# Hybrid mLSTM + latent-attention block on 8 cores: who copies x's second half out of PSUM, which splits run ahead of the attention branch, and how u2's first low parts are cut

## The chip, the cores and the metric

One Trainium2 chip, all 8 of its cores. Each core computes the output of 128 of the 1024 rows (its "own" rows) and nothing is exchanged between cores: each one computes for itself what its rows need of all 1024. The metric is the device time of the slowest core, in microseconds. A profiled execution shows the engines of each core: PE (TensorE matmul), PEld (its weight loads), DVE (VectorE), ACT (ScalarE), POOL (GpSimd), and SP (SyncE), which here only issues DMAs.

## The reference, cut to what matters

```python
ada = jax.nn.silu(c) @ w_ada[l] + b_ada[l]             # 6 x 1024 values: sh1 sc1 gt1 sh2 sc2 gt2
u = rmsnorm(h, g_mix[l]) * (1.0 + sc1) + sh1           # h = x, 1024 rows x 1024
z = u @ w_in[l]                                        # q, k, v, gates of mLSTM; latents; branch gates
... causal convolution, chunkwise mLSTM -> hm          # own rows: 128 x 512
y_m = hm @ w_branch_m[l]
... latent attention, 8 heads -> oa                    # own rows: 128 x 512
y_a = oa @ w_branch_a[l]
y = jax.nn.sigmoid(gate_m) * y_m + jax.nn.sigmoid(gate_a) * y_a
h = h + gt1 * (y @ w_out[l])
u2 = rmsnorm(h, g_ffn[l]) * (1.0 + sc2) + sh2
g_, up = split(u2 @ w_ffn_in[l])                       # 1024 -> 2 x 2816
h = h + gt2 * ((jax.nn.silu(g_) * up) @ w_ffn_out[l])  # 2816 -> 1024
return rmsnorm(h, g_final)
```

## The kernel before

**Split products.** Every float32 product of weights is done as three matmuls on halves of the operands: a high part (a copy to the type fp32r) and a low part (the value less its high part). `product` issues hi·hi, hi·lo and lo·hi. The weights come as 119 panels of 128 x 1024 (512 KB; six of them smaller). For panel n SP issues the load (`load_panel`), ACT makes the high part (`split_hi`, L169, tile `whi`), DVE the low part (`split_lo`, L176, tile `wlo`), and PE uses both. There are four slots (`SLOTS`) for split panels, so `split_hi(n)` waits until PE has used panel n-4 (`w_used`), and rings of 8 to 12 slots for raw panels, so that a load waits until DVE has made the low part of the panel 8 to 12 before it. The panel numbers of the last part: P_BM 37 to 40 (w_branch_m), P_BA 41 to 44 (w_branch_a), P_OUT 45 to 52 (w_out), P_FI 53 to 96 (w_ffn_in), then 97 to 118 (w_ffn_out).

**Order.** Each engine has its own instruction stream, written out by hand, and waits on semaphores; nothing is scheduled by a tool. An instruction that waits holds up all that stands behind it on its engine.

**The first stage** (`stage_project`) loads x as 8 tiles of 128 rows. A tile is scaled by its rms (`normed(t)` on DVE, L562; tiles 4 and 5 on ACT, L440), transposed by PE into a pair of PSUM banks (`turn(t)`, L750), copied back over x (`turned(t)`, on ACT L412 or on DVE L567), and then ACT applies scale and shift of u per feature block k: `features(k, half)` writes the high part `uhi` (L423) and the full value `conv` (L424) of one half of the rows, and DVE's `u_low` (L583) makes `ulo`. Scale and shift of block k come from `affine(k)`: two sums over a piece of w_ada on DVE (`ada_sums`, L311) and two small operations. Tiles 4 and 6 share a pair of banks (4, 5), tiles 5 and 7 another (6, 7): `turn(6)` must wait for the copy of tile 4, `turn(7)` for that of tile 5. PE multiplies the first half of the rows by block 0 ahead of the transposes of tiles 4 to 7, and then takes (block 1, half 0), (block 0, half 1), (block 1, half 1), and from block 2 on both halves together.

**The mix stage** (`stage_mix`) does the mLSTM and, interleaved, the 8 attention heads. At its end PE transposes hm (`turn_branch(0)`, L210), finishes the last pair of heads (`latent_out(3)`, L1226), and multiplies by the four P_BM panels (`branch_panel(0, j)`); behind panel j=0 come the last heads' outputs (`heads_out`, L1235), which DVE divides to `oa` (L1123), and behind panel j=2 the transpose of oa. ACT and DVE make the high and low part of the transposed branch (`branch_high` L216, `branch_low` L221).

**The tail stage** (`stage_tail`, the same block of instructions, without a barrier between) begins with P_BA's splits, P_BA's panels on PE, the gated sum (`mixed(i)`, L1387 and L1388) and its transposes (`turn_y`, L1481), w_out, the residual, u2 and the feed-forward part. SP issues the loads from panel 50 on only when PE has used the last P_BM panel:

```python
                if n == P_BM + RAW + XRAW + 1:
                    sp.wait_ge(m.w_used, P_BM + 4)
                    sp.dma_start(final[:, :], io.g_final.partition_broadcast(P)).then_inc(tail_landed, 16)
```

u2 is transposed by PE (L1505). Features 0 to 3 are then made on ACT (L1346, L1347), 4 to 7 on DVE (L1439) with a copy on ACT, and DVE's `u_low(a, b)` (L1434) makes the low parts two at a time; PE waits for the pair that a panel needs.

## Time and profile before

| | |
|---|---|
| median of the 2 runs shown | 408.18 us (402.33 and 414.03) |
| profiled execution | 402.93 us |
| its span on the slowest core (core 0) | 401.1 us; the other cores 394.9 to 400.0 |
| PE busy, DVE busy, ACT busy on core 0 | 358.2 (89%), 303.0 (76%), 254.3 (63%) |
| bytes moved on core 0 | 95.64 MB, mean 238 GB/s |

The span is counted on each core from its first to its last instruction; the device time is 1.8 us more than the longest span. All times below count from the start of the core's span. A clock of 1.00 in the rows is TensorE at 2.4 GHz, 0.50 is 1.2 GHz.

### The profile page before, as it was taken

The page shows a single profiled execution, that of the slowest core. Times are in us where ns is not written, and L with a number is a line of the kernel's source. Part 1 is how long each engine was busy: PE and PEld are TensorE (multiplying, and loading weights), DVE is VectorE, ACT ScalarE, POOL GpSimd, SP SyncE. Part 2 cuts the span into 40 slices and gives each one's busy share as a digit, 9 for nine tenths or more (in the row PEclk, how much of TensorE's full clock was granted, in tenths as well). Part 3 has the DMA queues.
Part 4 walks back from the last instruction along what each step waited for, and adds up shares of the span by engine and source line. Part 5 has one row for each costly group of instructions (what it writes and reads, how often), then busy time and mean ns, then how long its engine had stood idle before and what let it go on. Part 6 is the DMA issues. An engine that isn't in the chain of part 4 may idle for free.

```text
span 401.1 us, 5224 instructions; the slowest of 8 cores (394.9 to 401.1 us)
## 1 busy us (share of the span) xinstructions
PE 358.2 (89%) x1878; PEld 302.7 (75%) x1878; DVE 303.0 (76%) x443; ACT 254.3 (63%) x381; POOL 37.8 (9%) x46
## 2 busy tenths in 40 slices
PE   0376999999999999899989999788979999999992
PEld 0355778899999999587877898665858888887882
DVE  1377898988998436994865765539969999998984
ACT  2475757366463346878998725144878888787762
POOL 0129600000020000000014500000000000000000
PEclk9988999999999999999999999899989999999999
DMA  7999379999777926876100339719989999999941
GB/s 186 329 332 332 119 228 327 320 318 300 286 237 251 300 64 191 286 250 241 75 1 0 106 112 301 270 32 268 316 327 281 323 341 335 324 303 350 355 167 53
DMA packets 26636, 95.64 MB, mean 238 GB/s; under 512 B 2865, under 2 KB 2865, under 8 KB 26610
## 3 DMA queue, kind: packets, MB, share of 16 engines
q1 hardware_dynamic: 26610, 95.31, 72.4%
q8 instruction: 15, 0.25, 0.3%
q14 instruction: 11, 0.09, 0.1%
HBM read 94.77 MB, written 0.52 MB: 238 GB/s over the span
## 4 chain that ended last, share of the span: by engine, by line
issue 27%; PE 14%; ACT 5%; DVE 3%; DMA 3%; POOLq 0%; POOL 0%; ACTq 0%; DVEq 0%
DMA ada_late<-in_w_ada 3%; PE ps L1226 2%; PE ps L191 2%; PE ps L1245 2%; PE ps L193 2%; PE ps L192 2%; ACT whi L169 1%; PE ps L1150 1%; DVE wlo L176 1%; DVE ada_late L1079 1%; ACT xraw L966 1%; PE ps L1214 1%; PE ps L1160 1%; ACT prob L989 1%; PE ps L1200 1%
## 5 line engine op out<-in xcount | busy, mean ns | idle before, releaser
L169 ACT ACTIVATE whi<-raw 128x1024 fp32r<-128x1024 f32 (+2 forms) x53 | 54.1, 1034 | 26.2 <-PE ps L193 19.1
L176 DVE TENSOR_TENSOR wlo<-raw,whi 128x1024 fp32r<-128x1024 f32 (+2 forms) x53 | 62.4, 1196 | 8.1 <-ACT whi L169 7.7
L176 DVE TENSOR_TENSOR wlo<-xraw,whi 128x1024 fp32r<-128x1024 f32 x54 | 64.7, 1221 | 4.1 <-ACT whi L169 3.8
L169 ACT ACTIVATE whi<-xraw 128x1024 fp32r<-128x1024 f32 x54 | 56.4, 1059 | 12.4 <-PE ps L193 12.0
L191 PE MATMUL ps<-whi,uhi 128*128 128x296 f32 (+3 forms) x176 | 59.1, 336 | 1.9 <-DVE wlo L176 1.9
L192 PE MATMUL ps<-wlo,uhi 128*128 128x296 f32 (+3 forms) x176 | 58.9, 335 | 0.0
L193 PE MATMUL ps<-whi,ulo 128*128 128x296 f32 (+3 forms) x176 | 58.8, 334 | 0.0
L191 PE MATMUL ps<-uhi,whi 128*128 128x512 f32 (+1 forms) x96 | 35.5, 370 | 2.7 <-DVE ulo L583 2.7
L191 PE MATMUL ps<-whi,u2hi 128*128 128x512 f32 x88 | 36.4, 414 | 1.7 <-DVE u2lo L1434 1.7
L191 PEld LDWEIGHTS ps<-whi,uhi 128*128 128x128 f32 x176 | 33.1, 188 | 4.9 <-DVE wlo L176 3.2
L192 PE MATMUL ps<-wlo,u2hi 128*128 128x512 f32 x88 | 35.4, 403 | 0.0
L193 PE MATMUL ps<-whi,u2lo 128*128 128x512 f32 x88 | 35.4, 402 | 0.0
L192 PE MATMUL ps<-ulo,whi 128*128 128x512 f32 (+1 forms) x96 | 35.1, 366 | 0.0
L193 PE MATMUL ps<-uhi,wlo 128*128 128x512 f32 (+1 forms) x96 | 35.0, 365 | 0.0
L311 DVE SCALAR_TENSOR_TENSOR ada_raw<-ada_raw,csil 128x1024 f32<-128x1024 f32 x28 | 33.3, 1227 | 2.2 <-DMA ada_raw<-in_w_ada 2.2
L193 PEld LDWEIGHTS ps<-whi,ulo 128*128 128x128 f32 x176 | 33.0, 188 | 1.8
L192 PEld LDWEIGHTS ps<-wlo,uhi 128*128 128x128 f32 x176 | 33.1, 188 | 1.6
L750 PE MATMUL ps<-const,arena 128*128 128x128 f32 x64 | 10.6, 332 | 19.9 <-DVE arena L562 16.5
L750 PEld LDWEIGHTS ps<-const,arena 128*128 128x128 f32 x64 | 9.1, 173 | 21.5 <-issue 19.5
L191 PEld LDWEIGHTS ps<-uhi,whi 128*128 128x128 f32 x96 | 18.7, 195 | 7.6 <-issue 3.5
L176 DVE TENSOR_TENSOR wlo<-ada_raw,whi 128x1024 fp32r<-128x1024 f32 x12 | 14.6, 1222 | 12.5 <-ACT whi L169 12.4
L191 PEld LDWEIGHTS ps<-whi,u2hi 128*128 128x128 f32 x88 | 16.9, 192 | 5.9 <-issue 1.9
(275 smaller groups left out, 716.8 us busy)
## 6 DMA issues: line engine op xcount, KB each, us to landing
xraw<-in_panels SPq DMA_DIRECT2D x54, 512.0 KB, 11.4
raw<-in_panels SPq DMA_DIRECT2D x46, 512.0 KB, 9.8
ada_raw<-in_w_ada SPq DMA_DIRECT2D x14, 1024.0 KB, 10.2
gsig<-in_w_ada SPq DMA_DIRECT2D x6, 1024.0 KB, 8.9
ada_raw<-in_panels SPq DMA_DIRECT2D x12, 512.0 KB, 4.6
arena<-in_x SPq DMA_DIRECT2D x4, 1024.0 KB, 15.6
ada_late<-in_w_ada SPq DMA_DIRECT2D x8, 512.0 KB, 4.3
raw<-in_panels SPq DMA_DIRECT2D x4, 384.0 KB, 13.6
```

The costliest lines, as they stand in the source:

```text
L169: act.activation(m.whi[:, n % SLOTS, 0:width(n)], raw(m, n), ACT.Copy).then_inc(m.w_hi, 1)
L176: dve.tensor_tensor(m.wlo[:, n % SLOTS, 0:width(n)], raw(m, n), m.whi[:, n % SLOTS, 0:width(n)], ALU.subtract).then_inc(m.w_lo, 1)
L191: pe.matmul(out, lhs[0], rhs[0], start=start, stop=False)
L192: pe.matmul(out, lhs[0], rhs[1], start=False, stop=False)
L193: return pe.matmul(out, lhs[1], rhs[0], start=False, stop=stop)
L311: ins = dve.scalar_tensor_tensor(out=w, in0=w, scalar=1.0, in1=csil[:, :], op0=ALU.mult, op1=ALU.mult, accum_out=m.ada[:, 2 * n + i:2 * n ...
L750: mm = pe.transpose(banks(m, XT_BANK[t], D)[:, k * P:(k + 1) * P], xs[:, t, k * P:(k + 1) * P], m.ident)
L966: ins = act.activation(dd[:, t % 4, h * P:(h + 1) * P], src[:, h * P:(h + 1) * P], ACT.Exp, bias=a_[:, t, h:h + 1])
L989: act.activation(prob[:, h % 2, :], banks(m, 2 * (h % 2), S), ACT.Exp, bias=nb[:, h:h + 1], scale=SCALE, accum_out=rs[:, h:h + 1]).then_in ...
L1079: dve.scalar_tensor_tensor(out=late[:, n % 2, :], in0=late[:, n % 2, :], scalar=1.0, in1=m.csil[:, :], op0=ALU.mult, op1=ALU.mult, accum_o ...
L1226: mm = pe.matmul(banks(m, 6, 2 * P), m.ckv[:, t, :], pt[:, t, (g % 2) * 2 * P:(g % 2 + 1) * 2 * P], start=t == 0, stop=t == NC - 1)
L1245: mm = pe.matmul(banks(m, 6 + h // 2)[:, (h % 2) * 256:(h % 2) * 256 + VA], st[:, t, h * P:(h + 1) * P], m.vaug[:, t, h, :], start=t == 0, ...
```

## The change

Three parts, all in the order of instructions and in what they wait for; the arithmetic is the same. (1) First stage: of tiles 4 to 7, ACT copied 4 and 6, DVE 5 and 7; now ACT copies 4, 5 and 7 and DVE copies 6. ACT copies tile 4 ahead of `features(1, 0)` and not behind it. ACT's split of panel 1 stands between the copies of 5 and 7. DVE does both sums of w_ada piece 2 together, ahead of the low part of (block 0, half 1), and `affine(3)` ahead of the low part of block 2 as before, but with panel 1's low part one place earlier. (2) The high parts of P_BA and P_BA+1 move on ACT ahead of `branch_high(1)`, their low parts on DVE ahead of `branch_low(1)`, and PE transposes oa behind P_BM's panel j=1, not j=2. (3) u2's first two low parts are made one feature at a time, each as soon as its high part is there, and PE's first panel waits for one at a time; the next pair's moves behind the split of P_FI+1.

```diff
@@ stage_project, scalar: features() @@
-                act.wait_ge(xt_dve, 1 if half + n == 1 else 3)
-                act.wait_ge(xt_act, 3 if half + n == 1 else 5)
+                act.wait_ge(xt_dve, half + n)
+                act.wait_ge(xt_act, 3 * (half + n))
@@ stage_project, scalar @@
+            turned(4)
             features(1, 0)
-            turned(4)
-            turned(6)
+            turned(5)
+            split_hi(act, m, P_KM + 1)
+            turned(7)
             features(0, 1)
             features(1, 1)
-            split_hi(act, m, P_KM + 1)
@@ stage_project, vector @@
             u_low(2, 1, 0, 1)
-            turned(5)
-            turned(7)
-            ada_sums(dve, 2, 0)
+            turned(6)
+            affine(2)
             u_low(3, 0, 1, 1)
-            ada_sums(dve, 2, 1)
-            affine_of(2)
+            low(P_KM + 1, 1)
             u_low(4, 1, 1, 1)
-            low(P_KM + 1, 1)
+            affine(3)
             u_low(5, 2)
-            affine(3)
             affine(4)
@@ stage_project, tensor: turn(t) @@
-                    pe.wait_ge(*((xt_dve, 1), (xt_act, 1), (xt_act, 4), (xt_dve, 2))[t - 4])
+                    pe.wait_ge(*((xt_dve, 1), (xt_act, 1), (xt_act, 4), (xt_act, 5))[t - 4])
@@ stage_mix, scalar @@
             latent_out(AH // 2 - 1)
+            split_hi(act, m, P_BA)
+            split_hi(act, m, P_BA + 1)
             branch_high(act, m, 1)
@@ stage_mix, vector @@
+            split_lo(dve, m, P_BA)
             dve.wait_ge(late_done, 2 * (NADA - EARLY))
...
+            split_lo(dve, m, P_BA + 1)
             branch_low(dve, m, 1)
@@ stage_mix, tensor @@
-                if j == 2:
+                if j == 1:
                     pe.wait_ge(oa_ready, 1)
                     turn_branch(pe, m, 1, m.oa)
@@ stage_tail, vector @@
-                if k % 2:
-                    u_low(k - 5, k - 3)
+                if k < 6:
+                    u_low(k - 4, k - 3)
             split_lo(dve, m, P_FI + 1)
+            u_low(2, 4)
@@ stage_tail, tensor @@
-                            pe.wait_ge(u_lo, j + 1)
+                            pe.wait_ge(u_lo, j + 2 if j else k + 1)
```

In stage_tail the loops that made the splits of P_BA and P_BA+1 leave them out now.

On ACT in the first stage, around the copies (L412) of tiles 4 to 7; L423 and L424 are `features`, L169 the split of a panel. Before:

```order
L440 ACTIVATE arena<-arena,stat 128x1024 x2
L423 ACTIVATE uhi<-arena,aff 128x512
L424 ACTIVATE conv<-arena,aff 128x512
L412 ACTIVATE arena<-ps 128x1024 x2
L423 ACTIVATE uhi<-arena,aff 128x512
L424 ACTIVATE conv<-arena,aff 128x512
L423 ACTIVATE uhi<-arena,aff 128x512
L424 ACTIVATE conv<-arena,aff 128x512
L169 ACTIVATE whi<-raw 128x1024
```

Now:

```order
L440 ACTIVATE arena<-arena,stat 128x1024 x2
L412 ACTIVATE arena<-ps 128x1024
L423 ACTIVATE uhi<-arena,aff 128x512
L424 ACTIVATE conv<-arena,aff 128x512
L412 ACTIVATE arena<-ps 128x1024
L169 ACTIVATE whi<-raw 128x1024
L412 ACTIVATE arena<-ps 128x1024
L423 ACTIVATE uhi<-arena,aff 128x512
L424 ACTIVATE conv<-arena,aff 128x512
```

One copy stands ahead of `features(1, 0)`, one more has come to ACT, and panel 1's split stands ahead of the second half's features.

On DVE in the same place (here L567 and L568 are the copies, L583 and L584 the low parts, L311 the sums over w_ada). Before:

```order
L583 TENSOR_TENSOR ulo<-conv,uhi 128x512
L567 COPY arena<-ps 128x1024 x2
L311 SCALAR_TENSOR_TENSOR gsig,ada<-gsig,csil 128x1024
L583 TENSOR_TENSOR ulo<-conv,uhi 128x512
L311 SCALAR_TENSOR_TENSOR gsig,ada<-gsig,csil 128x1024
L572 TENSOR_TENSOR aff<-ada,cols 128x1
L573 SCALAR_TENSOR_TENSOR aff<-ada,cols 128x1
L583 TENSOR_TENSOR ulo<-conv,uhi 128x512
L176 TENSOR_TENSOR wlo<-raw,whi 128x1024
L583 TENSOR_TENSOR ulo<-conv,uhi 128x1024
```

Now:

```order
L584 TENSOR_TENSOR ulo<-conv,uhi 128x512
L568 COPY arena<-ps 128x1024
L311 SCALAR_TENSOR_TENSOR gsig,ada<-gsig,csil 128x1024 x2
L573 TENSOR_TENSOR aff<-ada,cols 128x1
L574 SCALAR_TENSOR_TENSOR aff<-ada,cols 128x1
L584 TENSOR_TENSOR ulo<-conv,uhi 128x512
L176 TENSOR_TENSOR wlo<-raw,whi 128x1024
L584 TENSOR_TENSOR ulo<-conv,uhi 128x512
L311 SCALAR_TENSOR_TENSOR ada_raw,ada<-ada_raw,csil 128x1024 x2
```

One copy has left DVE, and block 3's sums stand ahead of the low part of block 2 (128x1024), which comes next.

On DVE at the end of the mix stage, from the division to `oa` on. Before:

```order
L1123 TENSOR_TENSOR oa<-ps,rr 128x512
L1126 TENSOR_TENSOR gcol<-ada,cols 128x8
L221 TENSOR_TENSOR blo<-ps,bhi 128x512
L176 TENSOR_TENSOR wlo<-xraw,whi 128x1024
L1397 TENSOR_TENSOR arena<-ps,gsig 128x512
L176 TENSOR_TENSOR wlo<-xraw,whi 128x1024 x2
L1397 TENSOR_TENSOR arena<-ps,gsig 128x512
```

Now:

```order
L1123 TENSOR_TENSOR oa<-ps,rr 128x512
L176 TENSOR_TENSOR wlo<-xraw,whi 128x1024
L1127 TENSOR_TENSOR gcol<-ada,cols 128x8
L176 TENSOR_TENSOR wlo<-xraw,whi 128x1024
L221 TENSOR_TENSOR blo<-ps,bhi 128x512
L1400 TENSOR_TENSOR arena<-ps,gsig 128x512
```

Two panels' low parts stand ahead of the branch's low part and two fewer behind it.

## Rows read from the trace of the kernel before

**Rows 1.** The page's first line.

```profile
span 401.1 us, 5224 instructions; the slowest of 8 cores (394.9 to 401.1 us)
```

**Rows 2.** The view of all cores.

```profile
core 2: 400.0 us, clock 0.980
```

**Rows 3.** Timeline of PE: start, us, instruction, count, idle time before and releaser.

```profile
36.36 2.79 PE L750 MATMUL ps<-const,arena 128*128 128x128 f32 x16 [3.06 <-ACT arena L412]
...
40.23 0.63 PE L191 MATMUL ps<-uhi,whi 128*128 128x512 f32 x1
40.66 0.49 PE L192 MATMUL ps<-ulo,whi 128*128 128x512 f32 x1
...
48.64 0.48 PE L191 MATMUL ps<-uhi,whi 128*128 128x512 f32 x1
...
54.91 0.51 PE L191 MATMUL ps<-uhi,whi 128*128 128x512 f32 x1 [0.42 <-DVE ulo L583]
```

**Rows 4.** Timeline of ACT, the first stage.

```profile
33.79 0.81 ACT L423 ACTIVATE uhi<-arena,aff 128x512 fp32r<-128x512 f32 x1 [1.63 <-DVE aff L573]
...
35.21 1.00 ACT L412 ACTIVATE arena<-ps 128x1024 f32<-128x1024 f32 x1
...
40.50 0.82 ACT L423 ACTIVATE uhi<-arena,aff 128x512 fp32r<-128x512 f32 x1 [2.01 <-DVE arena L567]
```

**Rows 5.** Timeline of DVE, the first stage.

```profile
30.78 1.23 DVE L311 SCALAR_TENSOR_TENSOR ada_raw<-ada_raw,csil 128x1024 f32<-128x1024 f32 x1 [1.40 <-DMA ada_raw<-in_w_ada]
```

**Rows 6.** Busy time by stretch: PE, PEld, DVE, ACT, POOL, clock, DMA share, GB/s.

```profile
30.80:36.20 5.40, 2.14 (x16) 1.72 (x16) 5.25 (x10) 3.77 (x5) 5.07 (x6) 1.00 1.00 307
...
57.00:165.00 108.00, 108.00 (x653) 101.10 (x651) 85.68 (x145) 59.06 (x97) 3.66 (x5) 1.00 0.82 266
```

**Rows 7.** Timeline of PE from the branch to the feed-forward part.

```profile
269.63 0.47 PE L191 MATMUL ps<-whi,bhi 128*128 128x512 f32 x1 [1.58 <-DVE wlo L176]
...
275.46 0.66 PE L1481 MATMUL ps<-const,arena 128*128 128x128 f32 x4 [1.12 <-DVE arena L1388]
...
280.18 0.50 PE L191 MATMUL ps<-whi,yhi 128*128 128x512 f32 x1 [0.48 <-DVE wlo L176]
...
296.94 0.76 PE L191 MATMUL ps<-whi,u2hi 128*128 128x512 f32 x1 [1.71 <-DVE u2lo L1434]
```

**Rows 8.** Timeline of ACT, end of the mix stage.

```profile
266.68 0.60 ACT L216 ACTIVATE bhi<-ps 128x512 fp32r<-128x512 f32 x1 [4.70 <-PE ps L210]
267.17 3.89 ACT L169 ACTIVATE whi<-xraw 128x1024 fp32r<-128x1024 f32 x4
```

**Rows 9.** Timeline of DVE, the same stretch and u2.

```profile
263.45 0.69 DVE L1123 TENSOR_TENSOR oa<-ps,rr 128x512 f32<-128x512 f32 x1 [5.17 <-PE ps L1235]
...
277.56 0.69 DVE L1387 TENSOR_TENSOR arena<-ps,gsig 128x512 f32<-128x512 f32 x1
...
298.11 1.22 DVE L176 TENSOR_TENSOR wlo<-xraw,whi 128x1024 fp32r<-128x1024 f32 x1
```

**Rows 10.** Timeline of SP's DMA issues.

```profile
268.07 0.33 SPq L1306 DMA_DIRECT2D final<-in_g_final  x1
```

**Rows 11.** Busy time by stretch, core 0, columns as in Rows 6.

```profile
298.00:301.00 3.00, 3.00 (x10) 2.31 (x9) 3.00 (x5) 2.50 (x5) 0.00 (x0) 0.62 0.26 102
300.00:388.00 88.00, 88.00 (x387) 70.36 (x386) 81.19 (x84) 71.28 (x84) 0.00 (x0) 1.00 0.96 317
```

**Rows 12.** Busy time by stretch, core 2.

```profile
298.00:304.00 6.00, 5.66 (x23) 4.31 (x24) 6.00 (x8) 4.16 (x5) 0.00 (x0) 1.00 0.48 141
```

**Rows 13.** Core 0's splits on ACT from 300 on: count, ns, first and last start.

```profile
L169 ACT ACTIVATE whi<-xraw x42: 1047/1062/1067, 299.9 to 388.5; 128x1024 fp32r<-128x1024 f32 x42
L169 ACT ACTIVATE whi<-raw x20: 1050/1062/1066, 307.0 to 380.1; 128x1024 fp32r<-128x1024 f32 x20
```

**Rows 14.** Core 2, the raw ring from 300 on: ACT's waits, DMA times.

```profile
  DMA xraw<-in_panels: 1.3, 4
...
DMA to landing us min/median/max: 6.8/12.1/14.7
```

More of the change, by code:

```diff
@@ L1323, in y_high @@
                 act.activation(yhi[:, 4 * i:4 * i + 4, :], kn(banks(m, i), 4), ACT.Copy).then_inc(y_hi, 1)
-            for n in range(P_BM + SLOTS, P_OUT + 5):
+            for n in range(P_BA + 2, P_OUT + 5):
                 split_hi(act, m, n)
@@ L1394, in vector @@
             for i, c in enumerate(HALVES):
-                split_lo(dve, m, P_BA + 2 * i)
+                if i:
+                    split_lo(dve, m, P_BA + 2)
                 dve.wait_ge(m.w_used, P_BM + 2 * i + 2)
                 own.then(dve.tensor_tensor(ym[:, c], banks(m, 2 + i), m.gsig[:, 0:D][:, c], ALU.mult))
-                split_lo(dve, m, P_BA + 2 * i + 1)
+                if i:
+                    split_lo(dve, m, P_BA + 3)
             mixed(0)
```

## The prediction

> **What bounds the kernel now.** First the page's first line and the view of all cores [rows 1, 2]: core 0 is the slowest with 401.1 us, core 2 follows with 400.0. The profiled execution took 402.93 us, 1.83 more than its span; the sum below starts from 402.93. Of the two other runs shown, 402.33 agrees with it and 414.03 does not, so their median of 408.18 is no starting point for a sum of microseconds; I forecast against 402.3 to 402.9.
>
> Then PE's busy time by stretch: from 57 to 165 it is busy 108.00 of 108 us [rows 6]. So a gain made ahead of 57 is carried through the first stage. Next PE's timeline, for its pauses: 3.06 and 0.42 us in the first stage [rows 3], then 1.58, 1.12, 0.48 and 1.71 from the branch to u2 [rows 7]. From 300 to 388 PE is busy all the time again [rows 11]. By PE alone every pause that goes would be gained.
>
> The last view is of the loads, and it changes that. From 299.9 to 388.5 ACT starts 62 splits, one per 1.45 us [rows 13]; that is PE's pace. In the same 88 us the core receives 317 GB/s at a DMA share of 0.96 [rows 11]: 27.9 MB, or 53 panels of 0.524 MB, one per 1.65 us. The stock of loaded or requested panels, 12 at most, shrinks by 9. On core 2 it does run out: ACT waits four times, 1.3 us in all, and a load takes up to 14.7 us to land [rows 14]. **At the end of the kernel PE and memory are level**, and a PE that comes earlier finds panels that have not.
>
> **Part 1, x's second half.** PE ended the transposes before the pause at 36.36 - 3.06 = 33.30 and waited for ACT's copy of tile 4, which began only at 35.21, behind `features(1, 0)` of 33.79 [rows 3, 4]. ACT had sat idle for 1.63 us ahead of 33.79, so the copy (1.00) now fits there, ending at about 33.3. What is late next is tile 6's scaling on DVE, released like ACT at 33.8: about 34.5. Tile 7 waits for ACT's copy of tile 5, 35.2 to 36.2, and its transposes end at about 37.3, where PE's earlier pair ended at 36.36 + 2.79 = 39.15. ACT: split of panel 1, 36.2 to 37.3; copy of tile 7 to 38.4; `features(0, 1)`, twice about 0.75, to 40.0; before, it started at 40.50 and ended at 42.0. So 2.0 earlier. DVE makes the low part (0.6) by 40.6, and meanwhile had time for the copy of tile 6 and block 2's sums (36.0 + 1.2 + 2 x 1.2 + 0.3 = 39.9). PE's 24 matmuls of the second half follow at a pitch of (54.91 - 0.42 - 48.64) / 24 = 0.244 us [rows 3]: 40.6 + 5.8 = 46.4. DVE has block 2's low part at 40.6 + 1.15 + 0.6 + 2.6 + 1.15 = 46.1 (split, half low part, `affine(3)`, low part; a pass of 1024 columns takes 1.2, as [rows 5] shows, and its successor starts a little before its end). So block 2 starts at 46.4, not 48.64: 2.2 us; and the 0.42 at 54.91 goes, since block 3's chain is no later: 2.6. **Bounds:** below, if PE's half-rate stretch stays. It showed at 40.23 with a pitch of 0.43 [rows 3]; then the 12 matmuls ahead of the second half end at about 42.0 and not 40.3, block 2 starts at 47.8, and 1.2 is left. Above, 2.6. I take 2.4, near the top, because the pause ahead of that stretch shrinks from 3.06 to about 1.2 us.
>
> What the moved split hides behind: panel 1 must have landed by 36.2. Piece 1 of w_ada landed at 30.78 [rows 5]; behind it stand piece 2 and panel 1, 1.57 MB; at 307 GB/s [rows 6] they are here at 35.9. The margin is 0.3 us, and the split is only free because of it.
>
> **Part 2, the branch.** PE reached the first P_BA panel at 269.63 - 1.58 = 268.05 and waited for its low part, since ACT began the high parts at 267.17, behind `branch_high(1)` of 266.68 [rows 7, 8]. Now ACT can make P_BA's high part when PE has used panel j=0, at about 262.8, and P_BA+1's at 264.7. DVE: oa 263.45 to 264.1 [rows 9], P_BA's low part to 265.2, P_BA+1's to 266.9, `branch_low` to 267.5, half a microsecond ahead of PE. Then DVE works 0.6 + 1.15 + 0.6 + 1.15 and the gated sum 1.4, to 272.4; PE, three panels of 1.4 from 268.05, is there at 272.3, where `turn_y(0)` ran at 275.46 [rows 7]. The second sum, at 277.56 [rows 9], waits for PE's fourth panel: 272.9 + 1.4 = 274.3, so 3.2 earlier, and with it the panel at 280.18. For PE this part is worth 3.2 us; bounds 1.6 (only the first pause goes) and 3.2. The transpose of oa stands earlier by one panel; its work is the same, and the end of the last P_BM panel stays at 268.05.
>
> **Part 3, u2.** PE waits 1.71 us for the first pair's low part [rows 7]. One feature is ready about 0.8 earlier, but the second panel then waits for its split, at 298.11 [rows 9], which moves up by 0.7, and the third for its own, behind three low parts, up by 0.3. I take 0.3; bounds 0 and 0.8.
>
> **What the loads leave of it.** For PE the sum is 2.4 + 3.2 + 0.3 = 5.9 us. But SP issues the loads of the tail from 268.07 on, when the last P_BM panel is used [rows 10], and parts 2 and 3 do not move that. From there on memory delivers at its own rate, and the end follows the last panel. What can be gained in the tail is time in which memory stood idle because a slot was missing: on core 0 (1 - 0.26) x 3 = 2.2 us, on core 2 (1 - 0.48) x 6 = 3.1 us [rows 11, 12]. The load that ended that idle time was released by DVE's low part of 298.11, which now comes 3.5 earlier, so most of it fills. I take 2.0 of the 3.5 of parts 2 and 3; bounds 0 and 3.5. **Sum: 2.4 + 2.0 = 4.4, 402.93 - 4.4 = 398.5 us**; with its own bounds 397.4 to 399.8.
>
> Here a rule can be weighed. The rows give 317 GB/s with the neighbours loading too. The Trainium skill, "HBM Reference", section "Specifications (TRN2)", puts a core's share of its domain at about 358 GB/s when both cores stream. By that rate a panel would take 0.524 / 358 = 1.46 us, just PE's pace, the stock would hold, and the sum would be 402.93 - 5.9 = 397.0; this case's trace shows 11% less than that rate.
>
> **Rivals.** (A) Memory keeps up and PE's whole 5.9 us arrive: 397.0 (395.9 to 397.4). For it: core 0 has no DMA wait at its end as PE's busy 88 of 88 shows [rows 11], and the stock would start fuller. Against it: the stock shrinks by 9 panels at PE's present pace, and core 2's ran out [rows 14]. (B) Memory takes the whole tail: only part 1 is left, 400.5. For it: if the cores share what feeds them, which no row here shows, one core's idle time is the others' rate, and filling it on all at once gains nothing. Against it: a share of 0.26 is unused time [rows 11]. (C) The other side: the split ahead of tile 7's copy waits for its panel. ACT then holds up the copy, the features of the second half and PE, one for one. It eats part 1 when panel 1 lands 2.4 us late, at 38.6, and turns the sum to a loss from 4.4 us late, at 40.6, which needs a rate of 1.57 MB / 9.8 us = 160 GB/s; at 6 us late it gives 404.5. The 307 speaks against it; the margin of 0.3 for some of it. (D) The change does not do what it says: the pauses come back elsewhere, such as PE waiting for oa, now one panel earlier, with 0.6 us in hand (264.1 against 264.7): 402.
>
> **How the numbers follow.** Chances: forecast 0.45, A 0.25, B 0.20, C 0.04, D 0.06. The predicted time is the forecast's, 398.5. The range runs from A's far end, 395.9, less the 0.6 by which 402.33 and 402.93 differ, to C's beginning, 404: 395.3 to 404.0. Two per cent, about what a measurement of this kernel can tell from no change, is 8 us: no case reaches 394.3 by its terms alone, but A does with one or two half-rate stretches fewer on the slowest core, each worth a microsecond or two. Faster by over 2%: 0.15; within 2%: 0.81; slower by over 2%: 0.04.
>
> **What would show it.** Part 1: PE's pause ahead of tile 6 near 1.2 us, block 2 at about 46.4, the wait at 54.91 gone, no DMA wait of ACT near 36. Part 2: no pause at P_BA, `turn_y(0)` 3 us nearer to the end of the last P_BM panel. Part 3: PE starts on P_FI 0.8 earlier after its transposes, with a new short wait at the second panel. The loads: more and longer DMA waits of ACT after 350 on most cores, and PE no longer busy throughout. Without such waits it is A; with no idle memory left at 298 and nothing won, B. The forecast fails if the loads' rate changes from one execution to another by more than 2%, since 88 us of unbroken loading hang on it [rows 11].

## The result, and the profile after

| | time | runs |
|---|---|---|
| before | 402.22 us | median of 10; 402.13 of the 9 undisturbed ones |
| changed | 398.43 us | median of 11; 397.84 of the 9 undisturbed ones |
| ratio | 0.9898 | of the undisturbed ones; 95% interval 0.9872 to 0.9923 |

The change is worth about 4.1 us (402.22 x 0.0102), clear of zero and within the 2% that count here as no change. The forecast was 398.5. Beside other kernels on another occasion the same changed kernel gave 0.997 (0.9933 to 1.0008); why it can, the experiments show. In many executions some cores ran a stage at a lower clock, whatever the kernel, the last one about 10 us longer or the first about 15, so such cores are left out of the lengths of those stages below, and they make the medians of more than 409 us.

The profiled execution of the changed kernel took 399.19 us. The page's first line says which core set it:

```profile
span 397.4 us, 5225 instructions; the slowest of 8 cores (391.1 to 397.4 us)
```

The slowest is core 1 now; [rows 1] and most later groups of before are of core 0, so core 0 is shown first. Timeline of PE, core 0 (start, us, engine, line, instruction, count, idle time before and its releaser), answering to [rows 3]; the first line is the start of the first transposes, from which both kernels are counted here. In the kernel before that start was 16.23.

```profile
15.37 3.65 PE L748 MATMUL ps<-const,arena 128*128 128x128 f32 x16 [15.37 <-DVE arena L563]
...
32.95 1.09 PE L748 MATMUL ps<-const,arena 128*128 128x128 f32 x8 [1.00 <-DVE arena L563]
34.71 1.07 PE L748 MATMUL ps<-const,arena 128*128 128x128 f32 x8 [0.67 <-ACT arena L412]
39.41 0.50 PE L191 MATMUL ps<-uhi,whi 128*128 128x512 f32 x1 [0.82 <-DVE ulo L584]
46.47 0.47 PE L191 MATMUL ps<-uhi,whi 128*128 128x512 f32 x1 [1.19 <-DVE ulo L584]
```

The pause of 3.06 us has become 1.00 and 0.67, the one of 0.42 at block 3 is gone, and there are two new ones on this core: 0.82 ahead of x's second half and **1.19 ahead of block 2**. Only the second is new on all cores (0.74 to 1.19); a pause of 0.67 to 1.03 ahead of the second half stood on six of the eight cores in the kernel before too. Timeline of ACT, same core, answering to [rows 4]:

```profile
33.56 1.00 ACT L412 ACTIVATE arena<-ps 128x1024 f32<-128x1024 f32 x1
34.47 1.05 ACT L169 ACTIVATE whi<-raw 128x1024 fp32r<-128x1024 f32 x1
35.81 1.02 ACT L412 ACTIVATE arena<-ps 128x1024 f32<-128x1024 f32 x1 [0.30 <-PE ps L748]
```

The moved split (L169) starts at once behind the copy of tile 5: its panel is there. Timeline of DVE, same core, which ends at block 2's low part (128x1024):

```profile
38.67 0.68 DVE L584 TENSOR_TENSOR ulo<-conv,uhi 128x512 fp32r<-128x512 f32 x1
39.27 1.41 DVE L176 TENSOR_TENSOR wlo<-raw,whi 128x1024 fp32r<-128x1024 f32 x1
40.61 1.22 DVE L584 TENSOR_TENSOR ulo<-conv,uhi 128x512 fp32r<-128x512 f32 x1
41.76 1.41 DVE L311 SCALAR_TENSOR_TENSOR ada_raw<-ada_raw,csil 128x1024 f32<-128x1024 f32 x1
...
43.10 1.75 DVE L311 SCALAR_TENSOR_TENSOR ada_raw<-ada_raw,csil 128x1024 f32<-128x1024 f32 x1
...
45.10 1.22 DVE L584 TENSOR_TENSOR ulo<-conv,uhi 128x1024 fp32r<-128x1024 f32 x1
```

DVE goes without a gap and is late. The two sums of block 3 (L311) stand ahead of block 2's low part, which the change put there (in the kernel before, that low part stood ahead of them; the order listings show it, and the words on `affine(3)` ahead of the diff are wrong on this point).

Now the tail. PE, core 0, answering to [rows 7]:

```profile
268.65 0.66 PE L1486 MATMUL ps<-const,arena 128*128 128x128 f32 x4 [0.32 <-DVE arena L1390]
...
273.35 0.50 PE L191 MATMUL ps<-whi,yhi 128*128 128x512 f32 x1 [0.48 <-DVE wlo L176]
...
287.35 1.06 PE L1510 MATMUL ps<-const,arena 128*128 128x128 f32 x8 [0.33 <-DVE arena L1434]
289.29 0.47 PE L191 MATMUL ps<-whi,u2hi 128*128 128x512 f32 x1 [0.88 <-DVE u2lo L1438]
...
292.10 0.47 PE L191 MATMUL ps<-whi,u2hi 128*128 128x512 f32 x1 [1.18 <-DVE u2lo L1438]
```

1.58 is gone, 1.12 is 0.32, 0.48 has stayed, and 1.71 is 0.88 and 1.18. Core 1, the slowest, has one line that differs, and ACT's timeline there tells why:

```profile
290.97 1.06 PE L1510 MATMUL ps<-const,arena 128*128 128x128 f32 x8 [1.42 <-DVE arena L1434]
```

```profile
282.88 1.06 ACT L169 ACTIVATE whi<-xraw 128x1024 fp32r<-128x1024 f32 x1 [1.30 <-DMA xraw<-in_panels]
285.12 1.06 ACT L169 ACTIVATE whi<-xraw 128x1024 fp32r<-128x1024 f32 x1 [1.17 <-DMA xraw<-in_panels]
286.08 0.61 ACT L1339 ACTIVATE squares<-arena 128x512 f32<-128x512 f32 x1
...
288.64 0.61 ACT L1339 ACTIVATE squares<-arena 128x512 f32<-128x512 f32 x1
```

Before u2 ACT waits for two panels, the squares for u2's norm (`rmsnorm`) stand behind these splits on ACT, and PE's transposes of u2 wait for the squares' sum: 1.42 us instead of 0.33. Busy time by stretch on core 1 (columns as in [rows 6]), answering to [rows 11]:

```profile
256.00:262.00 6.00, 6.00 (x32) 5.07 (x30) 1.11 (x4) 1.41 (x3) 0.00 (x0) 1.00 0.75 296
262.00:268.00 6.00, 6.00 (x29) 4.75 (x28) 5.47 (x8) 4.31 (x5) 0.00 (x0) 1.00 0.05 7
...
300.00:388.00 88.00, 88.00 (x389) 70.37 (x388) 80.34 (x84) 69.66 (x83) 0.00 (x0) 1.00 0.93 311
```

From 300 on PE is busy 88.00 of 88 us, as before. The memory time of [rows 11, 12] is used now: from 292 to 304 no stretch of 6 us on any core has a share under 0.90, where each core of the kernel before had one of 0.37 to 0.88. What is still idle is the share of 0.05 from 262 to 268, ahead of the tail's loads; core 0 of the kernel before had 0.00 there.

To compare stages rather than totals, each core's trace is cut at four points and its end: PE's first transpose, the first matmul of the second stage (near 187), SP's issue of `final`'s load (the last P_BM panel is used), and PE's first transpose of u2 (L1510 above). Lengths in us, median and range over the cores:

| stretch | before | changed |
|---|---|---|
| first transpose to second stage | 171.9 (169.7 to 173.8 over all kernels with that first stage) | 170.4 (169.5 to 172.1 over all kernels with that one) |
| second stage to `final` | 76.1 on five cores, 76.4, 79.2, 79.7 | 76.1 on two, 76.6 to 77.0 on three, 78.5 on three |
| `final` to u2 | 26.10 (26.09 to 26.10) | 23.29 (23.28 to 24.39) |
| u2 to the end | 107.0 (107.0 to 107.4) | 106.4 (106.4 to 106.8) |

The second row is untouched by the change, and it differs by up to 4 us between cores for two reasons. The first is the granted clock. On core 1 of the changed kernel it makes 2.4 us (78.5 and not 76.1), by a stretch partly at the lower of the clock's two levels (1.2 and 2.4 GHz):

```profile
196.00:202.00 6.00, 5.18 (x46) 4.71 (x45) 5.83 (x15) 5.68 (x10) 0.00 (x0) 1.00 0.01 3
202.00:208.00 6.00, 6.00 (x35) 5.71 (x36) 4.26 (x5) 5.92 (x12) 0.00 (x0) 0.66 0.00 1
208.00:214.00 6.00, 6.00 (x27) 5.14 (x27) 1.41 (x3) 2.90 (x8) 2.55 (x2) 0.77 0.00 0
```

The second is a late piece of w_ada. DVE waits for it ahead of the heads' norm, and PE's transpose of hm (L210) waits for DVE. DVE's line of core 7 in after_again (the changed kernel once more, see below), whose second stage took 80.8 us, then PE's, then DVE's of core 0 in the kernel before, the slowest there:

```profile
252.42 1.23 DVE L1079 SCALAR_TENSOR_TENSOR ada_late<-ada_late,csil 128x1024 f32<-128x1024 f32 x1 [2.99 <-DMA ada_late<-in_w_ada]
```

```profile
256.20 0.82 PE L210 MATMUL ps<-const,gos 128*128 128x128 f32 x4 [3.26 <-DVE gos L1091]
```

```profile
251.96 1.23 DVE L1079 SCALAR_TENSOR_TENSOR ada_late<-ada_late,csil 128x1024 f32<-128x1024 f32 x1 [1.94 <-DMA ada_late<-in_w_ada]
```

The stage less PE's wait at L210 is 76.0 us on all 55 of 102 cores' traces whose clock was 1.00 throughout, 76.8 to 77.7 on 16 with a shorter stretch at the lower level, 78.4 to 78.5 on 30 with one as in the rows above, and 80.1 on one with more.

Since the time is that of the slowest of eight cores, and both differ from core to core and from one execution to the next, stage lengths say more than totals. The two profiled executions show it. Between their slowest cores (core 0 before, core 1 now) lie 3.7 us: 0.1 up to the first transpose, 0.2 in the first stage, 1.2 in the second, which the change does not touch, and 2.2 from `final` on.

### The profile page after: what moved, and what is told of

Read it like the earlier page. It is cut to its first block, busy times and chain, and to the rows that moved or that the text cites. A ratio compares the mean times of both kernels' runs of the same rounds, so it can differ in the third digit from the quotient of the medians.

```text
span 397.4 us, 5225 instructions; the slowest of 8 cores (391.1 to 397.4 us)
## 1 busy us (share of the span) xinstructions
PE 359.2 (90%) x1878; PEld 304.2 (77%) x1878; DVE 302.9 (76%) x443; ACT 255.7 (64%) x382; POOL 38.3 (10%) x46
## 4 chain that ended last, share of the span: by engine, by line
issue 27%; PE 15%; DVE 5%; ACT 5%; POOLq 0%; POOL 0%; DVEq 0%; ACTq 0%
PE ps L1228 3%; PE ps L191 2%; PE ps L192 2%; PE ps L193 2%; PE ps L1247 2%; DVE wlo L176 1%; ACT whi L169 1%; PE ps L203 1%; PE ps L1216 1%; PE ps L1202 1%; PE ps L1188 1%; ACT xraw L964 1%; ACT prob L987 1%; DVE ada_late L1079 1%; PE ps L1152 0%
## 5 line engine op out<-in xcount | busy, mean ns | idle before, releaser
L169 ACT ACTIVATE whi<-raw 128x1024 fp32r<-128x1024 f32 (+2 forms) x53 | 54.1, 1034 | 23.6 <-PE ps L193 19.4
L169 ACT ACTIVATE whi<-xraw 128x1024 fp32r<-128x1024 f32 x54 | 56.8, 1061 | 16.4 <-PE ps L193 12.4
L311 DVE SCALAR_TENSOR_TENSOR ada_raw<-ada_raw,csil 128x1024 f32<-128x1024 f32 x28 | 33.7, 1240 | 2.6 <-DMA ada_raw<-in_w_ada 2.6
```

The source lines that it names most:

```text
L169: act.activation(m.whi[:, n % SLOTS, 0:width(n)], raw(m, n), ACT.Copy).then_inc(m.w_hi, 1)
L311: ins = dve.scalar_tensor_tensor(out=w, in0=w, scalar=1.0, in1=csil[:, :], op0=ALU.mult, op1=ALU.mult, accum_out=m.ada[:, 2 * n + i:2 * n ...
```

## The experiments

### The parts apart

**p1_only**: x's second half alone, that is all of the diff up to `turn`; of it ACT's core:

```diff
+            turned(4)
             features(1, 0)
-            turned(4)
-            turned(6)
+            turned(5)
+            split_hi(act, m, P_KM + 1)
+            turned(7)
```

> The kernel before with part 1 alone. If the prediction's term holds, the stretch from PE's first transpose to the second stage's first matmul (171.9 us before, median of the cores) shortens by 2.4 us and the ratio is 0.994. If, as the trace of the changed kernel suggests (170.35), DVE's chain ahead of block 2 took the pause over, it shortens by 1.3 to 1.6 and the ratio is 0.996 to 0.997. Under both the stretch from the issue of final's load to the end stays at 133.1.

Measured: median 411.2 us, ratio 1.0042 (0.9964 to 1.0119), an interval too wide for 1.5 us. The spans of single cores over all executions (here and below those with a mean granted clock above 0.96) have a median of 396.5 us (32), where the kernel before on the same chip has 397.2 (66). By stage: first transpose to second stage 170.45 in the median of eight cores, `final` to u2 26.09, u2 to the end 107.0 to 107.7. Over all cores of five kernels with the old first stage the median is 172.01 (40 cores), of five with the new one 170.47 (36 cores). **Part 1 is worth 1.5 us, not 2.4**, and the tail did not move.

Most of the 1.5 us is not a shorter wait but the granted clock. From 36 to 42 it was below 0.90 on 26 of the 40 cores with the old first stage and on 8 of the 36 with the new one; medians of the stage are 172.1 and 171.7 on these. On the cores at full speed there they are 170.5 (14 cores) and 170.4 (28): as long before as after. By means the stage goes from 171.7 to 170.6, 1.1 us, and about 0.8 of it is that fewer cores have the slow stretch, which makes 1.8 us in the old first stage: (26/40 - 8/36) x 1.8.

**p2_only**: the branch's part alone.

```diff
+            split_hi(act, m, P_BA)
+            split_hi(act, m, P_BA + 1)
             branch_high(act, m, 1)
...
-                if j == 2:
+                if j == 1:
```

> The kernel before with part 2 alone. The first stage's stretch stays at 171.9. The stretch from the issue of final's load to PE's transposes of u2 falls from 26.10 to about 23.3. If memory holds the tail as predicted, the stretch from there to the end (107.0) grows on most cores and the whole tail gains about 2 us of 2.8: ratio 0.995. If the panels' lead is enough, the whole 2.8 arrives on most cores and only one or two of the eight lose about 1 us ahead of u2: ratio 0.993.

Measured: 414.58 us (400.28 to 435.37), no ratio; single cores' spans have a median of 394.1 us (38) against 397.2 (66). `final` to u2 took 23.28 on seven cores and 23.68 on one, instead of 26.10; u2 to the end 107.0, unchanged. Part 2 is worth 2.8 us. PE's timeline at u2, core 1:

```profile
288.30 0.47 PE L191 MATMUL ps<-whi,u2hi 128*128 128x512 f32 x1 [1.71 <-DVE u2lo L1440]
290.74 0.50 PE L191 MATMUL ps<-whi,u2hi 128*128 128x512 f32 x1 [0.81 <-DVE wlo L176]
```

Without part 3 PE waits 1.71 for the first low parts and then 0.81 for the second panel's: 2.52 us.

**p3_only**: u2's part alone.

```diff
-                if k % 2:
-                    u_low(k - 5, k - 3)
+                if k < 6:
+                    u_low(k - 4, k - 3)
             split_lo(dve, m, P_FI + 1)
+            u_low(2, 4)
```

> The kernel before with u2's first low parts one by one, and nothing else of the change. Theory: from u2's transposes to the end 106.4 instead of 107.0, so 0.6 us, of which a forecast by the splits of the next two panels left 0.3; the rest of the stages as before (26.1 from `final`'s load to the transposes). Rival: 0.3 or nothing, because memory sets the end there, and the 0.6 seen in the changed kernel comes from the earlier splits.

Measured: 402.8 and 403.0 us, no ratio; u2 to the end 106.4 to 106.6 on all eight cores, 26.1 ahead of it. The theory's 0.6 holds by stage, with old splits and old loads; the spans of single cores are too scattered to show it (398.4, 40 cores, against 398.3, 154). PE's timeline, core 6:

```profile
296.56 0.47 PE L191 MATMUL ps<-whi,u2hi 128*128 128x512 f32 x1 [0.88 <-DVE u2lo L1434]
...
299.37 0.48 PE L191 MATMUL ps<-whi,u2hi 128*128 128x512 f32 x1 [1.18 <-DVE u2lo L1434]
```

0.88 + 1.18 = 2.06, against 2.52: 0.46 of the 0.6 is seen in these two waits; a third, for the split of the panel behind, falls from 0.15 to 0.07.

### What holds up block 2

**low2_first**: the changed kernel with block 2's low part back ahead of block 3's sums.

```diff
-            affine(3)
             u_low(5, 2)
+            affine(3)
```

> The changed kernel with block 2's low part put back ahead of block 3's sums on DVE, as it was before the change. If DVE's chain ahead of block 2 is what part 1 lacks, PE's pause ahead of block 2 (0.7 to 1.2 us in the changed kernel) goes, the first stage's stretch falls from 170.35 by about 1 us, and block 3 follows without a pause or with less than 0.5. If the order of the two does not matter because PE would wait at block 3 instead, the stretch stays at 170.3.

**pool_later**: the changed kernel, with GpSimd's work on the angles of the positions held back behind the sums that DVE makes.

```diff
+            pool.wait_ge(ada_done, 8)
```

> The changed kernel with the angle computation on POOL held back until eight pieces of w_ada are summed, so that POOL is idle from about 30 to 60 us. If DVE's longer passes there (1.41 to 1.75 us for 1024 columns where 1.22 is usual, 0.57 for one column where 0.16 is usual) come from POOL's work at the same time, all passes are 1.22 and block 2 starts about 1 us earlier: first stage's stretch 169.4. If they come from something else (the loads), they stay and so does 170.35.

Measured: first transpose to second stage 168.9 (median of six cores) for low2_first and 168.6 (eight cores) for pool_later, against 170.5. That is not the clock: on cores at full speed from 36 to 42 it is 168.6 (five cores) and 168.6 (eight) against 170.4 (28). The pause ahead of block 2 is gone on all cores of both. In pool_later x's second half begins earlier too, 23.9 us after the first transpose against 24.5 in the changed kernel, and block 2 follows at 29.6 against 31.3 (medians). There is no ratio of totals, but the spans of single cores over all executions speak the same way: medians of 392.2 us (30 cores) and 391.4 (26), where the kernel before on the same chip has 397.2 (66) and p2_only, with the old first stage, 394.1 (38). DVE's timeline in pool_later, core 1, the passes shown above for the changed kernel:

```profile
39.16 1.22 DVE L176 TENSOR_TENSOR wlo<-raw,whi 128x1024 fp32r<-128x1024 f32 x1
40.29 0.69 DVE L585 TENSOR_TENSOR ulo<-conv,uhi 128x512 fp32r<-128x512 f32 x1
40.89 1.22 DVE L311 SCALAR_TENSOR_TENSOR ada_raw<-ada_raw,csil 128x1024 f32<-128x1024 f32 x1
...
42.04 1.22 DVE L311 SCALAR_TENSOR_TENSOR ada_raw<-ada_raw,csil 128x1024 f32<-128x1024 f32 x1
...
43.51 1.22 DVE L585 TENSOR_TENSOR ulo<-conv,uhi 128x1024 fp32r<-128x1024 f32 x1
```

and its PE at the second half; no pause follows up to 60:

```profile
39.29 0.50 PE L191 MATMUL ps<-uhi,whi 128*128 128x512 f32 x1 [0.69 <-DVE ulo L585]
```

With GpSimd idle the four passes ahead of the low part take 1.22, 0.69, 1.22 and 1.22 us; beside it they took 1.41, 1.22, 1.41 and 1.75, together 1.44 more, and PE waited 1.19. So either cure works alone: a shorter list ahead of the low part, or passes at their own speed.

The neighbour on GpSimd in the changed kernel, core 0:

```profile
40.14 1.14 POOL L374 TENSOR_TENSOR ang<-ang,gos 128x256 f32<-128x256 f32 x1
41.37 1.17 POOL L373 TENSOR_SCALAR gos<-turns 128x256 f32<-128x256 f32 x1
42.63 1.14 POOL L374 TENSOR_TENSOR ang<-ang,gos 128x256 f32<-128x256 f32 x1
```

The Trainium skill, "SBUF — State Buffer", section "SBUF: two separate sides", says that DVE instructions with two SBUF inputs and GpSimd ones that read SBUF lock each other out for whole instructions. This case's trace agrees that DVE loses time beside GpSimd and disagrees on the amount: a pass of 1.22 lost 0.19 us twice and 0.53 once where GpSimd's instructions of 1.14 us and more left gaps of 0.1. Of the changed kernel's 70 such passes of DVE that overlap GpSimd's work up to 60 us, over all cores, 26 took 1.28 us at most; that GpSimd's instructions become longer in turn, no row here shows clearly.

### Is memory a bound in the tail?

**early_loads**: the changed kernel, with three panels' loads ahead of SP's wait for the last P_BM panel and not behind it.

```diff
-                if n == P_BM + RAW + XRAW + 1:
+                if n == P_BM + 2 * RAW + XRAW:
                     sp.wait_ge(m.w_used, P_BM + 4)
```

> The changed kernel with one edit in the tail: SP issues the loads of the next three panels (1.5 MB) ahead of its wait for the last P_BM panel, instead of behind it, so that the transfers do not stand idle there. Theory M (memory is level with PE from the issue of `final` on, and on the cores that get less of it the squares ahead of u2 are held up): from `final`'s load to the first transpose of u2 all undisturbed cores take 23.3 us (now 23.3 to 24.4), from there to the end 106.4, and the total from `final` on is 129.7 on all of them (now 129.7 to 130.8); ScalarE waits for a DMA less often behind 280 us. Time against the changed kernel: 0.3 to 1 us less, since the slowest core is then often one that memory does not hold up. Rival PE (memory is never the bound, the differences between cores are noise): the stretch keeps its spread of 23.3 to 24.4 and the DMA waits stay as many.

Measured: `final` to u2 23.27 to 23.30 on **all eight cores**; ratio to before 0.9926 (0.9882 to 0.9971). The changed kernel did not run beside it, so what the edit brings is read from the stages. Between 262 and 300 us ACT waits for no DMA on any core; in the changed kernel it does on five of eight, up to 2.5 us. Busy time by stretch, core 6 of early_loads:

```profile
256.00:262.00 6.00, 6.00 (x31) 5.11 (x31) 1.34 (x3) 1.14 (x3) 0.00 (x0) 1.00 1.01 345
262.00:268.00 6.00, 6.00 (x30) 4.75 (x29) 5.22 (x7) 4.57 (x5) 0.00 (x0) 1.00 0.66 231
```

Against core 1 of the changed kernel (0.75 and 0.05) 231 - 7 GB/s in 6 us are 1.3 MB that no longer stand in the way later. Its PE ahead of u2:

```profile
290.15 1.06 PE L1510 MATMUL ps<-const,arena 128*128 128x128 f32 x8 [0.33 <-DVE arena L1434]
```

Not all is cured: u2 to the end is 106.4 on six cores, but 107.0 and 108.1 on two, where the ring runs out later.

**after_extra** and **before_extra**: the changed kernel and the one before, each with two loads more that nothing computes with. DVE's wait for `final` counts them too; no wait of DVE ends with one of them on any core.

```diff
                     sp.dma_start(final[:, :], io.g_final.partition_broadcast(P)).then_inc(tail_landed, 16)
+                    for spare in range(2):
+                        sp.dma_start(extra[:, spare, :], io.panels[n + spare, :, 0:PW]).then_inc(tail_landed, 16)
```

> The changed kernel with two extra loads of 0.524 MB each, issued right behind `final`'s load into a tile that nothing computes with; VectorE waits for them along with `final`, early in the tail. A panel costs memory about 1.65 us at 317 GB/s. Theory M (memory is level with PE in the tail): the tail from `final` on grows from 129.7 to 130.8 by 1.5 to 3.3 us on undisturbed cores, ScalarE's DMA waits reappear on most cores, ahead of u2 above all. Rival PE (memory has slack in the tail): the tail grows by less than 0.5 us.

> The kernel before with the same two extra loads (1.05 MB). If its pauses of PE in the branch left memory a slack of 2 us, as the forecast took it, the tail from `final` on grows from 133.1 by 0 to 1.5 us, clearly less than the changed kernel's. If memory's slack is the same in both (rival), it grows by as much as there, 1.5 to 3.3 us; if memory has slack everywhere, by nothing in both.

Measured, `final` to the end: changed kernel 132.5 to 135.2 (six cores, median 133.2; the two cores with a slow first stage 134.0 and 135.4), so 3.3 us more than its own median of 129.9. Before: 133.1 to 135.8 (median 134.8), 1.7 more than 133.1, and nothing more on two cores. 1.05 MB at 317 GB/s are 3.3 us, at the 332 that core 0 receives from 310 to 380 (below) 3.2. **The changed kernel pays all of it, the one before half**: it had some 1.6 us of memory time to spare, the changed one has none. ACT's and PE's lines, core 0 of after_extra, are core 1's of the changed kernel drawn larger:

```profile
283.55 1.06 ACT L169 ACTIVATE whi<-xraw 128x1024 fp32r<-128x1024 f32 x1 [2.55 <-DMA xraw<-in_panels]
```

```profile
290.95 1.06 PE L1513 MATMUL ps<-const,arena 128*128 128x128 f32 x8 [3.47 <-DVE arena L1437]
```

**before_early**: early loads in the kernel before.

> The kernel before with the early loads alone. In the kernel before PE's pauses leave memory time, so the edit should bring nothing: tail from `final` on 133.1 and 26.1 to the transposes, on all cores, as without it; ratio 0.998 to 1.002. If memory were behind there too, the cores above 133.1 would come down as in the changed kernel.

Measured: ratio 0.9994 (0.9966 to 1.0022), `final` to u2 26.1 on all cores, to the end 133.2 to 134.2 where before had 133.1 to 133.5. Early loads are worth nothing where PE pauses.

### The versions built from this

**best** has low2_first's, pool_later's and early_loads' edits, **pool_early** only the last two. **after_again** is the changed kernel beside them.

> The changed kernel with three edits: block 2's low part ahead of block 3's sums, GpSimd's angle work held back behind the eighth part of the ada sums, and the early loads. Expected on undisturbed cores: from PE's first transpose to the second stage 168.6 us (now 170.3, before 171.9), no pause of PE ahead of block 2, VectorE's 1024-column passes there 1.22 us instead of 1.4 to 1.75; the tail from `final` on 129.7 on all cores. Together 1.7 to 2.5 us less than the changed kernel, 5.5 to 6.5 less than the one before, ratio to before about 0.985. If instead the pauses ahead of block 2 are no loss (PE's half-rate stretch is simply moved), the first stage stays at 170.3 and the total at the changed kernel's.

> The changed kernel with the two edits that each worked alone: GpSimd's angle work held back, and the early loads. Expected on undisturbed cores: first stage 168.5 to 169, tail 129.7; 2 us less than the changed kernel on the same chip (ratio 0.995). The version with block 2's low part also ahead of block 3's sums showed 169.7; if that third edit is what costs it a microsecond, this one is back at 168.7; if the chip is (rival), this one shows 169.7 too, and the changed kernel beside it 171.

> The changed kernel as it is, beside the next ones on the same chip. Expected: 0.985 to 0.993 of the kernel before; the tail from `final` on between 129.7 and 130.9 us by core, as in its first profile.

| kernel | time (executions) | ratio to before | first stage | `final` to u2 | `final` to end |
|---|---|---|---|---|---|
| after_again | 400.2 to 402.6 (3) | 0.997 (0.9933 to 1.0008) | 170.4 | 23.27 to 24.13 | 129.7 to 132.0 |
| pool_early | 395.3 to 396.6 (4) | 0.9831 (0.9800 to 0.9862) | 168.9 | 23.28 to 23.30 | 129.7 to 130.7 |
| best | 397.5 (1) | none | 169.8 | 23.27 to 23.29 | 129.7 to 129.9 |

The changed kernel came out 0.7% worse than in its first comparison. Two of its terms vary from one execution to the next: memory takes up to 2.3 us of the tail of a core (132.0 against 129.7), and the second stage took 80.8 us on one core, by the late piece of w_ada shown above. pool_early takes most of the first away and brings 6.8 us against before (402.7 x 0.0169), the best of all; its single cores' spans have a median of 392.3 us, after_again's 395.4, the kernel before's 398.3. best (its spans have a median of 393.0 us against 398.8 for the kernel before on its occasion) brings nothing more than pool_early: both of its edits of the first stage cure one wait. Its first stage is even 0.9 us longer. A wait that pool_early does not have is part of it: about 80 us after the first transpose PE waits 0.15 to 1.49 us, by core, for a pass of DVE (L628). Whether that comes from the order of DVE's list or from the occasion stays open; best and pool_early did not run side by side.

## Why the prediction was right, and where it was not

The total was right within 0.1 us by the median of all eleven executions, within 0.7 by that of the nine. In outline the mechanism was too: PE's pauses shrink, memory takes some of it back. But terms were mis-sized in opposite directions, part 1 too high and the tail on most cores too low, and that they cancel so closely is luck. In part 1 the gain also came another way than by shorter waits.

**Part 1, forecast 2.4, measured 1.5.** The transposes and ACT's order went as said: the pause ahead of tile 6 is 1.00 on core 0 (forecast 1.2) and 0.56 to 1.90 on the others, and the second half begins 24.04 us after the first transpose (39.41 - 15.37), where the forecast's 40.6 - 16.23 is 24.37. The step that failed is "DVE has block 2's low part at 40.6 + 1.15 + 0.6 + 2.6 + 1.15 = 46.1". It had the passes in their right order, but priced them at 1.2 us each and 0.6 for the half one, after a single pass of 1.23 [rows 5]. GpSimd was busy beside that one as well (5.07 of 5.40 us [rows 6]), so one row could not show that its neighbours lose time. Beside GpSimd the four took 1.44 us more; block 2 began 31.10 us after the first transpose and not 46.4 - 16.23 = 30.17, and pool_later shows the pause gone with GpSimd's work.

The second thing that failed in part 1 is what was counted as sure. The forecast starts from core 0, which has the stretch at half rate that its lower bound feared: [rows 3] show it at 40.23. It left core 0. Busy time by stretch of core 0 in the kernel before, the clock being the third last number:

```profile
36.00:42.00 6.00, 5.64 (x26) 4.97 (x27) 3.53 (x5) 2.74 (x5) 5.58 (x6) 0.72 0.71 265
```

and of core 0 in the changed kernel:

```profile
36.00:42.00 6.00, 5.17 (x23) 3.87 (x22) 5.96 (x10) 5.88 (x7) 5.57 (x6) 1.00 0.89 283
```

The clock from 36 to 42 was 0.72 to 0.77 on five of eight cores before, and 0.72 on two of eight now. The forecast gave this stretch 1.2 of its 2.4 us. By the 76 cores above it is most of what arrived: at full clock the stage is as long before as after, since DVE's lateness ahead of block 2 takes back what the shorter pause at the transposes gives. PE's pauses from the transposes of tiles 6 and 7 to block 3 add up to 3.4 to 4.5 us on the changed kernel's six cores at full clock and to 3.6 to 4.5 on the three of the kernel before. Block 2 begins 31.0 to 31.9 us after the first transpose on the six, 29.7 to 31.4 on the three. That the stretch at the lower clock comes more seldom behind the shorter pause (1.00 and 0.67 for 3.06 on core 0) is counted, not explained. The margin for the moved split held: ACT waits for no DMA there on any core, and rival C did not come near.

**Part 2, forecast 3.2, measured 2.8.** The pause at P_BA went, and on core 0 `turn_y(0)` follows the issue of `final` by 268.65 - 264.05 = 4.6 us, where it was 275.46 - 268.07 = 7.4. The forecast put DVE's gated sum level with PE (272.4 against 272.3); it is 0.32 late, and that is most of what is missing. The pause of 0.48 moved with the rest and stayed as long, as in the forecast.

**Part 3, forecast 0.3, measured 0.6.** PE starts 0.83 earlier and waits again at the second panel, as said, though for the low part of the next pair (L1438), which the change put behind a split, and not for the panel's split. But the wait there grows from 0.81 to 1.18 only, not by the whole of what was won, and behind it there is nothing to pay.

**The loads, forecast to leave 2.0 of 3.5.** By PE the tail gives 2.8 + 0.6 = 3.4, so that sum was sized right, and on four of eight cores all of it arrives. The other cores lose 0.4 to 1.1 in the first profile, up to 2.3 in a later one. The forecast's 1.5 is the loss of a bad core, not of all; as the time is the slowest core's, it is not far off. Its sign came as well: behind 350 ACT waits for a DMA 37 times over the eight cores, 15.8 us in all, where it did so 19 times and 7.0 us before. PE loses little by these waits in this profile (u2 to the end 106.8 at most, and 106.4 without them; core 1's PE is busy 88.00 of 88), but up to 1.4 us in after_again (107.8). What the forecast missed is the other place: the bound bites 3 to 8 us ahead of u2 too, on the first panels loaded behind `final`, whose time of issue nothing in the change moves while PE now reaches them 3 us sooner. early_loads, which moves just that, takes `final` to u2 to 23.3 everywhere; after_extra shows no spare time left.

The rows that the forecast took its rate from were misread. The 317 GB/s from 300 to 388 [rows 11] include a dip at the start and the last 8 us, in which few panels are left to load. Busy time by stretch, core 0 of the kernel before, without them:

```profile
310.00:380.00 70.00, 70.00 (x311) 55.97 (x310) 64.98 (x71) 56.37 (x69) 0.00 (x0) 1.00 1.01 332
```

A panel takes 0.524 / 332 = 1.58 us, not 1.65, against PE's 1.45, and the stock of 12 shrinks by 9 also because the last load is issued at 374.1 and none follows. So the forecast had the right bound from too strong a reading. The Trainium skill, "HBM Reference", section "Specifications (TRN2)", puts a core's share at about 358 GB/s when both cores of a domain stream; this case's trace shows 332, 7% less.

Sum as measured: 1.5 + 2.8 + 0.6 = 4.9 on a core that memory leaves alone, less up to 1.1 on the one that sets the time: 3.8 to 4.9, around the 4.1 that the ratio gives. Rival A (all 5.9 arrive) fails by part 1, though its condition, that memory keeps up, holds on four of eight cores in the first profile. B (nothing of the tail) fails by the 23.3, and of D there is no sign: PE waits for oa on no core.

## What to carry to other kernels

Where work is dealt by the gaps of the engines, price each pass at what it takes beside its actual neighbour, not at its best; where a list is tight, put what another engine waits for first, and what it doesn't wait for last. When a pause goes, look for the loads whose issue does not move with it: they are the next wait, on some of the cores only. And where the time is the slowest core's, compare stage lengths core by core, and cores at full clock with cores at full clock; parts of 1 us each disappear in a total that one stretch of low clock moves by 2.4, and a gain can turn out to be such a stretch that went.

## What the runs showed of the hardware

- DVE's passes beside GpSimd's elementwise work, where they lost time (26 of 70 of the longest kind took 1.28 at most): 1.41 to 1.75 us instead of 1.22 (128x1024), 1.22 instead of 0.69 (128x512), and a 128x1 one 0.57 instead of 0.16, with GpSimd's instructions of 0.3 to 1.4 us on at most 256 elements a row. The last one is the dearest by ratio: the row of the changed kernel, core 0, then of pool_later, core 1.

```profile
38.04 0.57 DVE L573 TENSOR_TENSOR aff<-ada,cols 128x1 f32<-128x1 f32 x1
```

```profile
37.87 0.16 DVE L574 TENSOR_TENSOR aff<-ada,cols 128x1 f32<-128x1 f32 x1
```

- The same instruction stream gives 76.0 us between two fixed points at full clock and 78.4 to 78.5 with one stretch partly at the lower level, less one wait for a late load; of 102 cores' traces 55 are of the first kind and 30 of the second.
- Behind a pause of 3.06 us the granted clock was 0.72 from 36 to 42 on core 0 (behind one of 2.81 on core 1 it was 1.00), behind pauses of 1.00 and 0.67 it was 1.00; over all cores 26 of 40 were below 0.90 with the old first stage and 8 of 36 with the new one.
- With eight cores loading, a core received 326 to 334 GB/s (from 310 to 375 us in the changed kernel, from 310 to 378 in the one before), and its load took up to 17.0 us from issue to landing (changed kernel, core 1).
